# Gathering the rows of MoE units from normalised f32 rows instead of from two f32r halves, in a one-core decoder block

## The chip, the cores and the metric

The kernel runs on one core of one Trainium2 chip. The metric is the device time of one execution in microseconds. The kernel before was timed three times: 511.57, 513.31 and 513.35 us, median 513.31 us. The profile shown is of one more execution, which took 512.36 us.

## The reference, cut to what matters

The reference is one layer of a decoder for 256 tokens of 1024 channels: two sparse-attention mixers, then a mixture of 32 SwiGLU experts of which each token uses two, all under RMSNorm and adaLN modulation. The change lies between the second norm and the experts.

```python
h = rms_norm(x, g_norm2[l]) * (1.0 + sc2) + sh2
x = x + gt2 * hier_moe(h, ...)
...
# inside hier_moe; comb holds two weights other than zero per token
for e in range(N_EXPERTS):
    ye = (jax.nn.silu(hf @ w_expert_gate[e]) * (hf @ w_expert_up[e])) @ w_expert_down[e]
    out = out + comb[:, e:e + 1] * ye
```

A token's row needs to reach only the two experts that it chose. The kernel therefore gathers rows by a product with a matrix of zeros and ones.

## The kernel before, in words

Up to about 262 us of the span the kernel computes the mixers and `x1`, the residual stream in f32 (two row blocks `m` of 128 tokens). ScalarE then writes `x1n` (L995), which is `x1` times the reciprocal of its root mean square; the channels are stored by blocks. From `x1n` two more tiles are made. `x1hi` (L998, ScalarE) is the value rounded to f32r, a format that TensorE reads in one pass. `x1lo` (`low_rows`, L1492, VectorE) is what is left, also f32r. `x1n` and `x1lo` lie at the same address.

VectorE routes the tokens and writes `pick` (L1580): for 256 places it holds, per token, a one where the token goes and zeros elsewhere. A block of 256 places serves two units. The 32 experts are worked on in ten units (`MOE`): units 0 to 3 have two experts each with 64 places an expert, units 4 to 9 have four experts with 32 places each. So there are five blocks, `d` = 0 to 4, and block `d` serves units 2d and 2d+1.

A gather makes `xgT` of one block: for each of eight channel blocks `k`, the product of 128 channels of the rows with `pick`. It goes in four steps of two `k` each. The first two steps of block 0 are in `first_gathers` (L2117 to L2125, products recorded at L2123), all others in `gather` (L2127 to L2136, products recorded at L2135). ScalarE evicts steps 0 and 2, VectorE steps 1 and 3 (`xg_out`, L1013 and L1635), and both apply the modulation there. In `gather` a step is eight products: two `k`, two row blocks, high and low.

TensorE's order in unit `u` is written out in `rounds`: `gate_up(u)` (L2178), the turning of `pick` and its weights (L2253, L2257), half of the scatter of the unit before (L2225), one gather step for the next block, the other half of the scatter, the transposes of the activations (L2267), another gather step for the next block, and `down(u)` (L2195). The gate and up products, the down products and `x1n` are plain f32. Units 8 and 9 hold no gather. Each plain f32 product that is not a transpose appears in the trace as two TensorE instructions, each f32r product as one.

The weights of an expert are three transfers of 1 MB (gate, up, down), all issued by SyncE in the order of `stream` (L680). There are six slots for gate and up pairs and four for down weights. The gate and up pairs of later experts are issued (L643) when `gate_up(u)` has counted `gu_done`, the down weights (L647) when `down(u)` has counted `down_done`. In unit 0 the gate weights are issued already at `gate_first`, after the first half of `gate_up(0)`. The numbers of the experts after the sixth come from `order`, which VectorE writes after `ranking` (L1593).

Of the kernel before, what the change touches and what calls it, by code (L numbers as in the profile page):

```python
# [29 lines left out]
F32 = mybir.dt.float32  # L30
F32R = mybir.dt.float32r
I32 = mybir.dt.int32
ALU = mybir.AluOpType
ACT = mybir.ActivationFunctionType
AX = mybir.AxisListType.X

P = 128
D = 1024
S = 256
KD = D // P  # L40
M = S // P
# [149 lines left out]
def layer_kernel(nc, x, c, positions, w_ada, b_ada, g_norm1, w_in, g_kv_latent, w_kv_up, pe_cmp_k,  # L191
# [19 lines left out]
    def place(name, shape, dt, at):  # L211
        return nc.alloc_sbuf_tensor_at(name, shape, dt, offset=at)
# [108 lines left out]
    e = Map(keep.at)  # L321
# [5 lines left out]
    result_rows = e("result_rows", [P, M, D])  # L327
    e.at += 8192
    fifth = place("fifth", [P, 2, KD * CH], F32, fifth_at)
    x1hi = e("x1hi", [P, M, D], F32R)  # L330
    x1n = place("x1n", [P, M, D], F32, e.at)
    x1lo = e("x1lo", [P, M, D], F32R)
    gfbc = e("gfbc", [P, D])
    xgT = [e(f"xgT{n}", [P, KD, 2 * P]) for n in range(2)]
    pick = [e(f"pick{n}", [P, M, 2 * P], F32R) for n in range(2)]
# [35 lines left out]
    with ExitStack() as ctx:  # L371
        bank = [ctx.enter_context(nc.psum_tensor(f"bank{n}", [P, 512], F32)) for n in range(8)]

        def sem(name):
            return ctx.enter_context(nc.semaphore(name))
# [49 lines left out]
        unit_probs = sem("unit_probs")  # L425
        diag_ready = sem("diag_ready")
        rows_turned = sem("rows_turned")
        hi_ready = sem("hi_ready")
        lo_ready = sem("lo_ready")
        shift_ready = sem("shift_ready")  # L430
        y_ready = sem("y_ready")
        rt_shift = sem("rt_shift")
# [134 lines left out]
        def gathered(k, first=False):  # L567

            return bank[4 + k][:, 0:256] if first and k < 4 else bank[k // 2 % 2][:, k % 2 * 256:(k % 2 + 1) * 256]
# [33 lines left out]
        with nc.Block() as block:  # L603
# [158 lines left out]
            def _(act):  # L762
# [230 lines left out]
                act.wait_ge(rms_ready, 3)  # L993
                for m in range(M):
                    act.activation(by_blocks(x1n, m), by_rows(x1, m), ACT.Copy, scale=tiny[:, 4 + m:5 + m]).then_inc(rows_turned, 1)  # L995
                for m in range(M):
                    act.wait_ge(rows_turned, m + 1)
                    act.activation(x1hi[:, m, :], x1n[:, m, :], ACT.Copy).then_inc(hi_ready, 1)  # L998
                for n in range(2):
                    copy_out(f"gb{n + 2}", gt2bc[:, n * 512:n * 512 + 512], bank_of(f"gb{n + 2}")[:, :])  # L1000
                act.wait_ge(rt_shift, 1)
# [63 lines left out]
            def _(dve):  # L1065
# [420 lines left out]
                dve.wait_ge(rms_ready, 3)  # L1486
                drained(dve, "out3")

                def low_rows(m):

                    dve.wait_ge(hi_ready, m + 1)
                    dve.tensor_tensor(x1lo[:, m, :], x1n[:, m, :], x1hi[:, m, :].bitcast(F32), ALU.subtract).then_inc(lo_ready, 1)  # L1492

                drained(dve, "rsh")
                for m in range(M):
                    made(dve, f"rt{m}")
# [70 lines left out]
                def picks(d, r, source):  # L1567

                    first, _, width = MOE[2 * d]
                    n = 2 * P // width  # L1570

                    def of_places(which):
                        return source[:, :, which, first:first + n].unsqueeze(3).to_broadcast([P, M, n, width])

                    def columns(t):
                        return t[:, :, :].rearrange("p m (j s) -> p m j s", j=n)

                    buf = d % 2
                    slots = iota_slot[:, 0:width].unsqueeze(1).unsqueeze(1).to_broadcast([P, M, n, width])
                    dve.tensor_tensor(columns(pick[buf]), slots, of_places(0), ALU.is_equal).then_inc(pick_ready, 1)  # L1580
                    if source is table:
                        for m in range(M):
                            low_rows(m)
                        xg_out(0, 0, 0, first=True)
                        ranking()
                        xg_out(0, 1, 0)
                        ranked()
                        weights()
                        dve.wait_ge(comb_ready, 1)
                    dve.wait_ge(pick_ready, r * BLOCKS + d + 1)  # L1590
                    dve.tensor_tensor(columns(pickw[buf]), columns(pick[buf]).bitcast(F32), of_places(1), ALU.mult).then_inc(pickw_ready, 1)
# [150 lines left out]
            def _(pe):  # L1742
# [374 lines left out]
                def first_gathers():  # L2117

                    pe.wait_ge(pick_ready, 1)
                    for n, (src, ready, m) in enumerate((s, w, m) for s, w in ((x1hi, hi_ready), (x1lo, lo_ready)) for m in range(M)):  # L2120
                        pe.wait_ge(ready, m + 1)
                        for k in range(4):
                            ins = pe.matmul(gathered(k, True), src[:, m, k * P:(k + 1) * P], pick[0][:, m, :], start=(n == 0), stop=(n == 3))  # L2123
                            if n == 3 and k % 2 == 1:
                                ins.then_inc(xg_done, 1)  # L2125

                def gather(d, step, r):  # L2127

                    half = step % 2
                    pe.wait_ge(pick_ready, r * BLOCKS + d + 1)  # L2130
                    pe.wait_ge((xgT_act, xgT_dve)[half], 2 * (r * BLOCKS + d) + step // 2)
                    for j in range(2):
                        k = 2 * step + j
                        for n, (src, m) in enumerate(((s, m) for s in (x1hi, x1lo) for m in range(M))):
                            ins = pe.matmul(bank[half][:, j * 256:(j + 1) * 256], src[:, m, k * P:(k + 1) * P],  # L2135
                                            pick[d % 2][:, m, :], start=(n == 0), stop=(n == 3))  # L2136
                    ins.then_inc(xg_done, 1)

                def turn_table():
# [184 lines left out]
```

## Time and profile before

| What | Value |
|---|---|
| Median of three runs | 513.31 us |
| Profiled execution, its own time | 512.36 us |
| Its span | 510.6 us |
| TensorE busy | 432.8 us, 85% of the span |
| VectorE, ScalarE, GpSimd busy | 233.5, 166.1, 99.9 us |
| HBM read | 159.47 MB |
| Chain that ended last: TensorE, DMA, VectorE, ScalarE | 62%, 20%, 9%, 4% |

The shares of busy time are means over stages that differ. In the last part, from about 278 us on, the experts are computed: there the chain of waits goes through TensorE alone up to 346.5 us, and after that by turns through TensorE and the transfers of expert weights. All times below are microseconds from the start of the span. The end of a TensorE instruction in the trace is modelled, so the distance of two starts tells more of its cost than its duration.

### The profile page before, as it was taken

What the parts mean: (1) busy time and instruction counts of PE and PEld (TensorE: products, weight loads), DVE (VectorE), ACT (ScalarE), POOL (GpSimd) and SP (SyncE); (2) the same over time, 40 slices, a digit from 0 to 9 for tenths busy, and PEclk for the clock granted to TensorE, in tenths of its full rate; (3) what the DMA queues carried; (4) which work ended last, traced back from release to release, by engine and by line L of the source; (5) the groups of instructions that cost most, each with busy time, mean ns of one, the idle gap of its engine ahead of it and who ended that gap; (6) DMA issues with size and microseconds to landing.
All of it is one profiled execution on the core that took longest, in us unless ns stands there. A gap on an engine that the chain in (4) does not pass through costs nothing.

```text
span 510.6 us, 8695 instructions
## 1 busy us (share of the span) xinstructions
PE 432.8 (85%) x3467; PEld 301.1 (59%) x3467; DVE 233.5 (46%) x613; ACT 166.1 (33%) x317; POOL 99.9 (20%) x92
## 2 busy tenths in 40 slices
PE   1679999999999999899998999998646849666893
PEld 0359999987988876799997554444131413312231
DVE  1351360438596977377547555466043420313023
ACT  4054534553656555625175112112010100100103
POOL 3006998444343050001700000000000000000000
PEclk9969999999999999999999999999787977889788
DMA  7997974525839876943999889999999999998962
GB/s 285 413 333 235 348 247 166 171 79 169 324 93 366 294 288 282 346 149 137 418 419 388 323 324 382 406 402 388 424 425 422 423 422 420 425 404 331 424 240 87
DMA packets 53792, 161.14 MB, mean 316 GB/s; under 512 B 5770, under 2 KB 31475, under 8 KB 41715
## 3 DMA queue, kind: packets, MB, share of 16 engines
q1 hardware_dynamic: 53040, 159.44, 81.6%
q10 hardware_dynamic: 642, 1.08, 0.6%
q8 instruction: 29, 0.48, 0.4%
q14 instruction: 17, 0.13, 0.1%
q0 software_dynamic: 64, 0.02, 0.0%
HBM read 159.47 MB, written 1.05 MB: 314 GB/s over the span
## 4 chain that ended last, share of the span: by engine, by line
PE 62%; DMA 20%; DVE 9%; ACT 4%; SPq 2%; issue 2%; DVEq 0%
PE bank L1801 20%; PE bank L2178 16%; DMA ring<-in_w_expert_up_dram 6%; DMA extra<-in_w_expert_up_dram 6%; DMA ring<-in_w_ada_dram 5%; PE bank L2062 5%; PE bank L2195 5%; DMA fifth<-in_w_expert_up_dram 4%; ACT probs L904 3%; PE bank L1772 2%; PE bank L2135 2%; PE bank L2211 1%; PE bank L1902 1%; PE bank L2225 1%; SPq L643 1%
## 5 line engine op out<-in xcount | busy, mean ns | idle before, releaser
L538 POOL TENSOR_TENSOR ring_lo<-ring,whi 128x512 fp32r<-128x512 f32 x72 | 95.7, 1363 | 150.3 <-ACT whi L802 150.3
L2178 PE MATMUL bank<-ring,xgT 128*32 128x512 f32 (+2 forms) x352 | 82.2, 664 | 24.0 <-DMA ring<-in_w_expert_up_dram 11.9
L2178 PEld LDWEIGHTS bank<-ring,xgT 128*32 128x32 f32 (+1 forms) x352 | 25.6, 131 | 78.2 <-issue 76.3
L802 ACT ACTIVATE whi<-ring 128x2048 fp32r<-128x2048 f32 (+1 forms) x26 | 47.1, 1822 | 21.3 <-DMA ring<-in_w_in_dram 20.9
L2195 PE MATMUL bank<-ring,aT 128*32 128x512 f32 (+1 forms) x88 | 36.8, 694 | 17.9 <-DMA more<-in_w_expert_down_dram 17.2
L2178 PE MATMUL bank<-extra,xgT 128*32 128x512 f32 (+2 forms) x112 | 51.2, 615 | 0.0
L1673 DVE SCALAR_TENSOR_TENSOR thg<-thg,bank 128x256 f32<-128x256 f32 x10 | 4.2, 421 | 84.8 <-ACT thg L1028 84.8
L2178 PE MATMUL bank<-fifth,xgT 128*32 128x512 f32 (+1 forms) x80 | 42.6, 694 | 0.0
L1801 PE MATMUL bank<-whi,hThi 128*128 128x256 f32 (+1 forms) x144 | 41.0, 285 | 1.1 <-DVE hTlo L1159 1.1
L1801 PE MATMUL bank<-ring_lo,hThi 128*128 128x256 f32 (+1 forms) x144 | 40.7, 283 | 0.0
L1801 PE MATMUL bank<-whi,hTlo 128*128 128x256 f32 (+1 forms) x144 | 40.6, 282 | 0.0
L1028 ACT ACTIVATE thg<-bank 128x256 f32<-128x256 f32 x10 | 3.8, 383 | 103.5 <-PE bank L2178 103.5
L1801 PE MATMUL bank<-hThi,whi 128*128 128x256 f32 x128 | 36.9, 288 | 0.0
L1801 PE MATMUL bank<-hTlo,whi 128*128 128x256 f32 x128 | 36.2, 283 | 0.0
L1801 PE MATMUL bank<-hThi,ring_lo 128*128 128x256 f32 x128 | 36.2, 283 | 0.0
L1772 PE MATMUL bank<-ring,condB 128*32 128x256 f32 x384 | 26.4, 423 | 9.3 <-DMA ring<-in_w_ada_dram 5.7
L1695 DVE SCALAR_TENSOR_TENSOR y<-bank,yw,gt2bc 128x512 f32<-128x512 f32 x18 | 13.5, 751 | 43.3 <-PE bank L2195 43.3
L2195 PE MATMUL bank<-more,aT 128*32 128x512 f32 (+1 forms) x112 | 33.3, 750 | 0.0
L2195 PE MATMUL bank<-extra,aT 128*32 128x512 f32 (+1 forms) x56 | 33.3, 750 | 0.0
L2195 PEld LDWEIGHTS bank<-ring,aT 128*32 128x32 f32 (+1 forms) x88 | 8.3, 130 | 39.8 <-issue 39.3
L1035 ACT ACTIVATE yhi<-y 128x512 fp32r<-128x512 f32 x16 | 10.1, 630 | 62.9 <-DVE y L1695 62.9
L1801 PEld LDWEIGHTS bank<-whi,hThi 128*128 128x128 f32 x144 | 27.7, 192 | 1.7 <-DVE hTlo L1159 1.3
(364 smaller groups left out, 1005.0 us busy)
## 6 DMA issues: line engine op xcount, KB each, us to landing
ring<-in_w_ada_dram SPq DMA_DIRECT2D x24, 1024.0 KB, 9.6
ring<-in_w_expert_gate_dram SPq DMA_DIRECT2D x21, 1024.0 KB, 11.0
ring<-in_w_expert_up_dram SPq DMA_DIRECT2D x21, 1024.0 KB, 13.0
ring<-in_w_in_dram SPq DMA_DIRECT2D x16, 1024.0 KB, 10.9
more<-in_w_expert_down_dram SPq DMA_DIRECT2D x14, 1024.0 KB, 16.6
ring<-in_w_expert_down_dram SPq DMA_DIRECT2D x9, 1024.0 KB, 15.8
extra<-in_w_expert_down_dram SPq DMA_DIRECT2D x7, 1024.0 KB, 13.7
extra<-in_w_expert_gate_dram SPq DMA_DIRECT2D x6, 1024.0 KB, 10.1
```

The lines of the kernel that those rows point to most:

```text
L538: ins = eng.tensor_tensor(lo[:, w], chunk(kind, n)[:, w], hi[:, w].bitcast(F32), ALU.subtract)
L643: sp.dma_start(pair_slot(i)[:, q, :], w[number].rearrange("o (p k) n -> p (o k n)", p=P)).then_inc(pair_landed[i % DOUBLES], 16)
L802: act.activation(split_part(kind, n)[0][:, w], chunk(kind, n)[:, w], ACT.Copy).then_inc(first_hi if half == 0 else whi_ready, 1)
L904: ins = act.activation(p[:, h, 0:nk], p[:, h, 0:nk], ACT.Exp, bias=stats[:, so + 1, h:h + 1], accum_out=stats[:, so + 2, h:h + 1])
L1035: act.activation(yhi[:, s], y[:, s], ACT.Copy).then_inc(yhi_ready, 1)
L1695: dve.scalar_tensor_tensor(to[:, s], bank[4 + n][:, :], yw[u % 2][:, 0:1], gt2bc[:, s], ALU.mult, ALU.mult).then_inc(y_ready, 1)
L1772: ins = pe.matmul(b[32 * q:32 * q + 32, 0:CH], condB[:, k, :], w[:, k % 2, q * CH:(q + 1) * CH], start=(k == 0), stop=(k == KD - 1), tile_ ...
L1801: ins = pe.matmul(dst, stationary(k)[u], moving(k)[v], start=(k == 0 and j == 0), stop=(k == KD - 1 and j == 2))
L2062: ins = pe.matmul(b[:, n * S:(n + 1) * S], w[u][:, i, (t % 4) * P:(t % 4) * P + P], o[v][:, i, :], start=(i == 0 and j == 0), stop=(i == P ...
L2135: ins = pe.matmul(bank[half][:, j * 256:(j + 1) * 256], src[:, m, k * P:(k + 1) * P], pick[d % 2][:, m, :], start=(n == 0), stop=(n == 3))
L2178: ins = pe.matmul(bank[2 + pb][rows_of, part.start * FF:part.stop * FF], xgT[d % 2][:, k, pb * P + j * width:pb * P + (j + 1) * width], pa ...
L2195: ins = pe.matmul(bank[4 + half][rows_of, :], aT[u % 2][:, t, rows_of], down_slot(first + j)[:, t, half * 512:half * 512 + 512], start=(t ...
```

## The change

The two tiles of halves go. The gathers read `x1n` in plain f32 and view `pick` as plain f32 too. ScalarE's two copies and VectorE's two subtractions are gone, `x1n` has a place of its own, and the waits on `hi_ready` and `lo_ready` become waits on `rows_turned`. In `first_gathers` the loop over `k` is now the outer one, so that step 0 is complete before step 1 begins.

```diff
-    x1hi = e("x1hi", [P, M, D], F32R)
-    x1n = place("x1n", [P, M, D], F32, e.at)
-    x1lo = e("x1lo", [P, M, D], F32R)
+    e.at += 8192
+    x1n = e("x1n", [P, M, D])
...
-                for m in range(M):
-                    act.wait_ge(rows_turned, m + 1)
-                    act.activation(x1hi[:, m, :], x1n[:, m, :], ACT.Copy).then_inc(hi_ready, 1)
...
-                def low_rows(m):
-
-                    dve.wait_ge(hi_ready, m + 1)
-                    dve.tensor_tensor(x1lo[:, m, :], x1n[:, m, :], x1hi[:, m, :].bitcast(F32), ALU.subtract).then_inc(lo_ready, 1)
...
                     if source is table:
-                        for m in range(M):
-                            low_rows(m)
                         xg_out(0, 0, 0, first=True)
...
                     pe.wait_ge(pick_ready, 1)
-                    for n, (src, ready, m) in enumerate((s, w, m) for s, w in ((x1hi, hi_ready), (x1lo, lo_ready)) for m in range(M)):
-                        pe.wait_ge(ready, m + 1)
-                        for k in range(4):
-                            ins = pe.matmul(gathered(k, True), src[:, m, k * P:(k + 1) * P], pick[0][:, m, :], start=(n == 0), stop=(n == 3))
-                            if n == 3 and k % 2 == 1:
-                                ins.then_inc(xg_done, 1)
+                    for k in range(4):
+                        for m in range(M):
+                            pe.wait_ge(rows_turned, m + 1)
+                            ins = pe.matmul(gathered(k, True), x1n[:, m, k * P:(k + 1) * P], pick[0][:, m, :].bitcast(F32),
+                                            start=(m == 0), stop=(m == M - 1))
+                        if k % 2 == 1:
+                            ins.then_inc(xg_done, 1)
...
-                        for n, (src, m) in enumerate(((s, m) for s in (x1hi, x1lo) for m in range(M))):
-                            ins = pe.matmul(bank[half][:, j * 256:(j + 1) * 256], src[:, m, k * P:(k + 1) * P],
-                                            pick[d % 2][:, m, :], start=(n == 0), stop=(n == 3))
+                        for m in range(M):
+                            ins = pe.matmul(bank[half][:, j * 256:(j + 1) * 256], x1n[:, m, k * P:(k + 1) * P],
+                                            pick[d % 2][:, m, :].bitcast(F32), start=(m == 0), stop=(m == M - 1))
```

On TensorE at the gathers of block 0 the order of the program before is the following; the first four steps of the gather stand between the counting of tokens and the products that put the experts in order.

```order
1287 L1762 MATMUL bank<-ones,ident 128x128 x3
1288 L2123 MATMUL bank<-pick_155,x1hi 128x256 x8
1289 L2123 MATMUL bank<-pick_155,x1lo 128x256 x8
1290 L2135 MATMUL bank<-pick_155,x1hi 128x256 x2
1291 L2135 MATMUL bank<-pick_155,x1lo 128x256 x2
```

The same place after the change, with the line numbers of the changed file; the products of the third and fourth step follow one another without a break here, and the products that put the experts in order come next.

```order
1287 L1749 MATMUL bank<-ones,ident 128x128 x3
1288 L2110 MATMUL bank<-pick_153,x1n 128x256 x8
1289 L2123 MATMUL bank<-pick_153,x1n 128x256 x8
1290 L2145 MATMUL bank<-places,numbers 32x32
1291 L2146 MATMUL bank<-places,tokens 128x32
```

Sixteen products of the first two steps became eight, and sixteen of the other two became eight.

On TensorE inside unit 1 the program before has, between the gate and up products and the down products:

```order
1359 L2225 MATMUL bank<-ylo,putT_159 128x512
1360 L2135 MATMUL bank<-pick_156,x1hi 128x256 x2
1361 L2135 MATMUL bank<-pick_156,x1lo 128x256 x2
1362 L2135 MATMUL bank<-pick_156,x1hi 128x256 x2
1363 L2135 MATMUL bank<-pick_156,x1lo 128x256 x2
1364 L2225 MATMUL bank<-yhi,putT_159 128x512
```

After the change the same stretch, here up to the second gather step of the unit and the down products (L2183), reads:

```order
1345 L2213 MATMUL bank<-ylo,putT_157 128x512
1346 L2123 MATMUL bank<-pick_154,x1n 128x256 x4
1347 L2213 MATMUL bank<-yhi,putT_157 128x512
1348 L2213 MATMUL bank<-ylo,putT_157 128x512
1349 L2213 MATMUL bank<-yhi,putT_157 128x512
1350 L2213 MATMUL bank<-ylo,putT_157 128x512
1351 L2255 MATMUL bank<-ident,act_rows 128x128 x2
1352 L2123 MATMUL bank<-pick_154,x1n 128x256 x4
1353 L2183 MATMUL bank<-more_190,aT_164 64x512
```

Each gather step has four products where it had eight; its neighbours stand as before.

## Rows read from the trace of the kernel before

**Rows 1.** The page's 40 slices of 12.8 us: DMA share in tenths, GB/s.

```profile
DMA  7997974525839876943999889999999999998962
GB/s 285 413 333 235 348 247 166 171 79 169 324 93 366 294 288 282 346 149 137 418 419 388 323 324 382 406 402 388 424 425 422 423 422 420 425 404 331 424 240 87
```

**Rows 2.** The chain of waits, 287 to 474 us: start us, us, what.

```profile
287.20 1.05 PE bank L2135 x8
...
293.05 6.87 PE bank L2178 x32
...
303.97 0.95 PE bank L2135 x8
...
308.52 6.87 PE bank L2178 x32
...
339.47 7.05 PE bank L2178 x64
...
348.47 13.34 DMA ring<-in_w_expert_up_dram
...
361.95 9.40 PE bank L2178 x64
...
462.48 10.77 DMA extra<-in_w_expert_up_dram
```

**Rows 3.** Windows of 1 us: PE busy (instructions), PEclk, DMA share, GB/s.

```profile
281.00:282.00 1.00, 1.00 (x10) 1.00 0.00 0
300.00:301.00 1.00, 1.00 (x8) 1.00 0.04 16
317.00:318.00 1.00, 1.00 (x10) 1.00 0.55 164
346.00:347.00 1.00, 1.00 (x14) 1.00 1.01 426
461.00:462.00 1.00, 1.00 (x9) 1.00 0.02 8
```

**Rows 4.** TensorE's timeline at the first gathers: start us, us, engine, line, operation, idle.

```profile
271.83 1.20 PE L2123 MATMUL bank<-pick,x1hi 128*128 128x256 f32 x8
272.86 0.64 PE L2123 MATMUL bank<-pick,x1lo 128*128 128x256 f32 x4
273.84 0.74 PE L2123 MATMUL bank<-pick,x1lo 128*128 128x256 f32 x4 [0.34 <-DVE x1lo L1492]
275.55 0.47 PE L2135 MATMUL bank<-pick,x1hi 128*128 128x256 f32 x2 [0.97 <-ACT xgT L1013]
...
277.63 0.24 PE L2157 MATMUL bank<-places,numbers 32*32 32x32 f32 x2
```

**Rows 5.** ScalarE's timeline at the removed copies.

```profile
264.23 3.91 ACT L995 ACTIVATE x1n<-x,tiny 128x1024 f32<-128x1024 f32 x2
267.95 1.99 ACT L998 ACTIVATE x1hi<-x1n 128x1024 fp32r<-128x1024 f32 x2
```

**Rows 6.** VectorE's timeline at the removed subtractions.

```profile
271.44 2.35 DVE L1492 TENSOR_TENSOR x1lo<-x1n,x1hi 128x1024 fp32r<-128x1024 f32 x2
```

**Rows 7.** The chain of waits at an f32 product with 128x128 weights, 512 columns.

```profile
100.22 3.44 PE bank L1864 x8
```

**Rows 8.** TensorE's products of f32, 256 columns wide, two at a time.

```profile
156.92 2.00 PE L1937 MATMUL bank<-ksT,qbT 64*128 64x256 f32 x16
```

**Rows 9.** The weight loads of these products.

```profile
156.92 1.60 PEld L1937 LDWEIGHTS bank<-ksT,qbT 64*128 64x128 f32 x16 [0.17 <-issue]
```

**Rows 10.** SyncE's timeline: issue of two batches of gate and up weights.

```profile
346.68 0.33 SPq L643 DMA_DIRECT2D ring<-in_w_expert_gate_dram  x1
...
461.05 0.33 SPq L643 DMA_DIRECT2D ring<-in_w_expert_gate_dram  x1
```

**Rows 11.** TensorE's waits from 278 us: line, waited for, us in total, times, longest.

```profile
PE bank L2195 <- DMA more<-in_w_expert_down_dram: 17.2, 3, 6.4
```

More of the change, by code:

```diff
@@ L427, in layer_kernel @@
         rows_turned = sem("rows_turned")
-        hi_ready = sem("hi_ready")
-        lo_ready = sem("lo_ready")
         shift_ready = sem("shift_ready")
```

## The prediction

> **What bounds the kernel now.** I read the page's slices first, then the chain of waits from the first gather on, then one-microsecond windows, and last the timelines of the engines around the places that the change touches.
>
> In the slices the reader is to see that the transfers run at 420 GB/s and over from slice 28 on (counted from 0, so from 358 us), but not before: slices 21 to 27 hold 388, 323, 324, 382, 406, 402 and 388 [rows 1]. So the stage of the experts has two halves. In the first the transfers have gaps, in the second, up to about 458 us, they have none.
>
> The chain says who makes the gaps. Up to 346.5 us it lies on TensorE without a break: `gate_up(1)` starts at 293.05, `gate_up(2)` at 308.52, and `gate_up(4)` at 339.47 [rows 2]. A unit of two experts therefore takes 15.47 us of TensorE (308.52 - 293.05). Its six transfers of 1.05 MB take 15.0 us at 420 GB/s, so TensorE is the slower of the two by a hair, and the queue runs dry once a unit. The windows show this: the transfers stand at 0 GB/s at 281 us, 16 at 300 and 164 at 317 [rows 3]. At 346.5 `gate_up(4)` ends and SyncE issues four pairs at once [rows 10]. From there the chain goes by turns through transfers (13.34 us) and gate and up products (9.40 us) [rows 2]. A unit of four experts is 12.6 MB, 30 us, and TensorE waits: 17.2 us in three waits for down weights alone, the longest 6.4 us [rows 11].
>
> So before 346.5 us a microsecond added to TensorE moves the issue of later weights, and after it a microsecond on TensorE is covered by waits.
>
> **The halves that go.** ScalarE loses 1.99 us behind `x1n` [rows 5]. VectorE loses 2.35 us of subtractions [rows 6]. In the chain this mattered at one place: the last four low products of the first gathers waited 0.34 us for `x1lo`, and then the eviction of step 0 came so late that TensorE stood another 0.97 us before the third step [rows 4]. Both stalls go. `x1n` is ready at 268.1 us [rows 5], well before `pick` allows the first product at 271.83 [rows 4], so the wait that takes their place costs nothing. Router steps of VectorE do not read these tiles.
>
> **The price of a product.** An f32r product of 256 columns costs 0.119 us: a step of eight takes 0.95 us [rows 2]. No f32 product of the new form, full array and 256 columns, stands in the trace. Two rows bound it. The f32 product with 128x128 weights and 512 columns, whose weights change with each product, took 3.44 us for eight instructions, 0.43 us each, so 0.215 us for 256 columns [rows 7]. Products of 256 columns on 64 rows, two at a time, took 2.00 us for sixteen instructions, so at most 0.25 us for a pair, the last one's tail included [rows 8]. An f32 product is two instructions. I take 0.215 us each, 0.43 us a product, against 0.238 us for the high and low pair that it replaces. Below, the bound is the f32r price of 0.119 us for an instruction, as if width alone counted. Above, it is 0.315 us: 0.215 us plus one weight load of 0.10 us laid bare (1.60 us for sixteen loads) [rows 9]. I choose 0.215 because both rows agree on it and the sixteen loads of rows 9 ran beside the products of rows 8.
>
> The weight loads are the one thing that could break this. In rows 8 and 9 sixteen loads fitted under sixteen products of half the rows. The Trainium skill (TensorE: Matmul & The Clock Gate, section "Weight-path perf modes — Fast Weight Load (FWL) and DoubleRow") says that the fast way of loading weights is used with 128 columns of weights and only when the type is not FP32. By that rule the new gathers could lose it, and their loads of 128x128 under 256 columns might show; no row here has that form. This is the fourth rival below, whose price comes from rows 9.
>
> **The start.** Before, from the first product at 271.83 to `put_in_order` at 277.63 the gathers of block 0 took 5.80 us, stalls included [rows 4]. Now they are 16 products, 32 instructions: 32 x 0.215 = 6.88 us. Their evictions do not stop them: step 0 is complete after 3.44 / 2 = 1.72 us, its eviction of about 1 us ends long before the third step wants the bank at 3.44 us. Start: +1.1 us. Behind TensorE, VectorE's ranking begins about 1 us later, since it follows the eviction of step 1 in VectorE's order. That moves `order` and the combining weights along, but by no more than TensorE itself moves, so nothing new waits for them.
>
> **The units.** Units 0 to 3 hold two gather steps each, all on the unbroken chain, between `gate_up` and `down`. A step is 8 x 0.215 = 1.72 us against 0.95 us; the first of unit 0 took 1.05 us, where the extra 0.1 us is a changeover that stays [rows 2]. So 8 x 0.77 = 6.2 us. Both triggers of SyncE move along: `down_done` of a unit and all that comes after. The eight steps of units 4 to 7 cost the same on TensorE, 1.5 us a unit, but lie before waits of up to 6.9 us for weights (the transfer that ended the wait in [rows 2] and those of rows 11). They cost nothing, as long as the queue holds the next weights; if that cover were gone they would add up to 6.2 us. The end of `gate_up(4)`, and with it the issue of four pairs, moves by 1.1 + 6.2 = 7.3 us.
>
> **What the queue gives back.** In the run before, the queue was not empty when that batch was issued: it moved 426 GB/s in the window of 346 us [rows 3]. The first transfer was issued at 346.68 [rows 10] and the fourth landed at 348.47 + 13.34 = 361.81 [rows 2], 15.13 us later. The batch at 461.05 [rows 10] met an empty queue, 8 GB/s in its window [rows 3], and its fourth transfer landed at 462.48 + 10.77 = 473.25 [rows 2], 12.20 us after the first issue. So 2.9 us of the wait at 346 us were backlog. After the change a unit takes 17.0 us of TensorE against 15.0 us of transfers, so the queue is empty at each trigger and the fourth transfer lands 12.2 us after the issue. Of the 7.3 us, 2.9 us are given back: 4.4 us remain. From there to the end the transfers and the last units follow in the same order and at the same distances.
>
> **Sum.** 512.36 + 4.4 = 516.8 us for an execution like the profiled one. The median of the runs shown is 0.95 us above it: 513.31 + 4.4 = 517.7 us, 0.86% slower. The forecast's own range goes from 516 us (the queue gives back a microsecond and a half more) to 519.5 us (0.23 us an instruction: 32 of the start and 64 of units 0 to 3 make 96 x 0.015 = 1.4 us more).
>
> **Rivals.**
> First, nothing is given back: the 15.13 us were not backlog but the pace of transfers issued in that stage, and all 7.3 us reach the end, 520.6 us. For it speaks that the transfers of that stage are slower than 420 GB/s in the slices [rows 1]; against it the full rate at 346 us, before the new batch could flow. Chance 0.12.
> Second, the stream of weights is the bound throughout and hides nearly all: 0 to 2 us, 514 us. For it speaks that transfers and TensorE are within 0.5 us of each other per unit; against it the dry queue at 281, 300 and 317 us [rows 3]. Chance 0.13.
> Third, the other side: an f32 instruction of 256 columns costs 0.119 us, as the f32r one. Then a step costs what it did, and the start of 32 x 0.119 = 3.8 us plus an eviction latency of 0.2 us saves 1.8 us of stalls: 511.5 us. Rows 7 and 8 speak against it; it decides below 0.18 us an instruction for the start (5.80 / 32). Chance 0.04.
> Fourth, the weight loads show: 0.315 us an instruction. The start costs 32 x 0.315 - 5.80 = 4.3 us, the eight steps 8 x (2.52 - 0.95) = 12.6 us, less 2.9: 14 us, 527 us. Chance 0.04.
>
> **How the numbers follow.** The forecast has 0.67, the rivals 0.12, 0.13, 0.04 and 0.04. I name 517.7 us. The range of 515.0 to 521.0 us holds the forecast and the first rival and leaves out most of the others. A time within 0.5% of before, 2.6 us, can't be told from no change: that is up to 515.9 us. Faster by more has 0.02: the third rival gives 1.8 us, which lies inside the bound, and only its far edge lies outside. Within it has 0.18 (the rest of the third, nearly all of the second, and the lower edge of the forecast), slower 0.80.
>
> **What would show it.** In the changed trace: eight TensorE instructions a gather step, 1.72 us in the chain; `put_in_order` 6.9 us after the first product; the end of `gate_up(4)` near 353.8 us; zero or near zero GB/s just before each trigger in units 0 to 4; the fourth transfer of the batch landing 12.2 us after its first issue; `gate_up(5)` near 366.4 us, and all later units at the old distances. The forecast is wrong if the steps cost other than 1.72 us, if transfers after 358 us show gaps that they had not, or if `gate_up(5)` has not moved by 4 to 5 us.

## The result, and the profile after

The changed kernel took 519.85 us (median of four runs, 516.05 to 522.04) against 513.33 us for the kernel before (four runs, 511.57 to 515.21): a ratio of 1.0112, 95% interval 1.0073 to 1.015. Six more runs of it, made beside the experiments, gave 517.15 us against 513.37 us, a ratio of 1.0075, interval 1.005 to 1.01. A ratio here is an estimate from the runs of both kernels, not the quotient of the two medians. The change makes the kernel slower by about 1%. Two slow executions, one of 1052.33 us among the 23 of the kernel before that stand beside the first experiments and one of 527.85 us of the filled kernel before, count in no ratio. The profiled execution of the changed kernel took 516.05 us, with a span of 514.2 us; that of before took 512.36 us, with a span of 510.6 us.

The page of the changed kernel, the two rows of slices that answer to [rows 1] (DMA share in tenths, GB/s):

```profile
DMA  7997975625749876935997889999999999997972
GB/s 286 411 328 247 349 228 169 187 80 178 290 122 364 302 290 251 374 104 192 422 418 318 328 298 366 379 398 354 424 424 421 421 423 421 424 421 307 425 305 87
```

Slices 21 to 27, counted from 0, hold 318, 328, 298, 366, 379, 398 and 354 GB/s, where before they held 388, 323, 324, 382, 406, 402 and 388. Slices 28 to 34 hold 420 to 425 GB/s in both kernels. So the transfers lose time in the first half of the experts' stage, as in the forecast.

The chain of waits of the changed kernel from unit 0 to `gate_up(5)` answers to [rows 2] (L2123 is a gather step, L2166 gate and up products, L2213 the scatter):

```profile
288.41 1.83 PE bank L2123 x8
...
295.78 6.87 PE bank L2166 x32
...
304.39 1.73 PE bank L2123 x8
306.12 0.92 PE bank L2213 x4
...
312.57 6.87 PE bank L2166 x32
...
346.17 7.05 PE bank L2166 x64
...
355.17 11.22 DMA ring<-in_w_expert_up_dram
...
366.52 5.64 PE bank L2166 x33
```

A gather step takes 1.73 us, where it took 0.95 us; the first one in unit 0 takes 1.83 us instead of 1.05 us. A unit takes 16.79 us (312.57 - 295.78) instead of 15.47 us. `gate_up(4)` starts at 346.17 instead of 339.47, and `gate_up(5)` at 366.52 instead of 361.95.

One-microsecond windows of the changed kernel, as in [rows 3] (PE busy, PEclk, DMA share, GB/s):

```profile
282.00:283.00 1.00, 1.00 (x11) 1.00 0.00 0
295.00:296.00 1.00, 1.00 (x6) 1.00 0.16 57
302.00:303.00 1.00, 1.00 (x9) 1.00 0.38 156
318.00:319.00 1.00, 1.00 (x8) 1.00 1.04 442
335.00:336.00 1.00, 1.00 (x6) 1.00 1.07 451
353.00:354.00 1.00, 1.00 (x11) 1.00 0.41 164
354.00:355.00 1.00, 1.00 (x6) 1.00 0.88 139
```

The transfers stand at 0 GB/s in the three windows from 281 to 284 us, ahead of the issue at 283.23 us; before, only the window of 281 us was at 0. Ahead of the next gate weights, issued at 302.83 us, they run nearly dry (57 GB/s from 302.40 us on). Ahead of the issues at 319.63 and 336.42 us they do not: the windows of 318 and 335 us hold 442 and 451 GB/s. At 353 us, when the batch of four pairs is issued, the queue is already at 164 GB/s; before it moved 426 GB/s at that place.

TensorE's timeline of the changed kernel at the gathers of block 0, as in [rows 4]:

```profile
271.84 3.62 PE L2110 MATMUL bank<-pick,x1n 128*128 128x256 f32 x16
275.30 3.62 PE L2123 MATMUL bank<-pick,x1n 128*128 128x256 f32 x16
278.85 0.24 PE L2145 MATMUL bank<-places,numbers 32*32 32x32 f32 x2
```

The 32 instructions run without a gap, and the products that order the experts start 7.01 us after the first gather (278.85 - 271.84) instead of 5.80 us. Both stalls that stood there are gone, and the start is later all the same.

The issue of the first transfer of the batch, on SyncE's timeline of the changed kernel, answers to [rows 10]:

```profile
353.38 0.33 SPq L640 DMA_DIRECT2D ring<-in_w_expert_gate_dram  x1
```

Its fourth transfer landed at 355.17 + 11.22 = 366.39, 13.01 us after this row, where it had been 15.13 us before.

### The profile page after: what moved, and what is told of

Same layout as the page of the kernel before. It is cut to its first block, busy times and chain, and to the rows that moved or that the text cites. A ratio compares the mean times of both kernels' runs of the same rounds, so it can differ in the third digit from the quotient of the medians.

```text
span 514.2 us, 8691 instructions
## 1 busy us (share of the span) xinstructions
PE 443.5 (86%) x3467; PEld 310.9 (60%) x3467; DVE 232.4 (45%) x611; ACT 164.1 (32%) x315; POOL 99.9 (19%) x92
## 3 DMA queue, kind: packets, MB, share of 16 engines
HBM read 159.47 MB, written 1.05 MB: 312 GB/s over the span
## 4 chain that ended last, share of the span: by engine, by line
PE 60%; DMA 21%; DVE 8%; SPq 4%; ACT 4%; issue 2%; DVEq 0%
PE bank L1788 20%; PE bank L2166 14%; DMA ring<-in_w_expert_up_dram 6%; PE bank L2049 5%; DMA ring<-in_w_ada_dram 4%; DMA extra<-in_w_expert_up_dram 4%; DMA fifth<-in_w_expert_up_dram 4%; DMA ring<-in_w_expert_down_dram 4%; PE bank L2123 3%; PE bank L2183 3%; ACT probs L901 3%; PE bank L1759 2%; PE bank L1889 1%; SPq L640 1%; DVE probs L1289 1%
## 5 line engine op out<-in xcount | busy, mean ns | idle before, releaser
L2166 PE MATMUL bank<-ring,xgT 128*32 128x512 f32 (+2 forms) x352 | 80.8, 655 | 21.1 <-DMA extra<-in_w_expert_up_dram 9.2
L2166 PEld LDWEIGHTS bank<-ring,xgT 128*32 128x32 f32 (+1 forms) x352 | 25.0, 130 | 74.6 <-issue 72.6
L2166 PE MATMUL bank<-extra,xgT 128*32 128x512 f32 (+2 forms) x112 | 50.4, 607 | 0.0
L2183 PE MATMUL bank<-ring,aT 128*32 128x512 f32 (+1 forms) x88 | 35.0, 668 | 15.6 <-DMA more<-in_w_expert_down_dram 15.0
L2166 PE MATMUL bank<-fifth,xgT 128*32 128x512 f32 (+1 forms) x80 | 40.8, 669 | 0.0
L2123 PE MATMUL bank<-pick,x1n 128*128 128x256 f32 x144 | 33.9, 380 | 0.0
L2183 PE MATMUL bank<-more,aT 128*32 128x512 f32 (+1 forms) x112 | 31.2, 709 | 0.0
L2183 PE MATMUL bank<-extra,aT 128*32 128x512 f32 (+1 forms) x56 | 31.2, 710 | 0.0
L2183 PEld LDWEIGHTS bank<-ring,aT 128*32 128x32 f32 (+1 forms) x88 | 7.8, 125 | 37.3 <-issue 35.9
```

The costliest lines, as they stand in the source:

```text
L2123: ins = pe.matmul(bank[half][:, j * 256:(j + 1) * 256], x1n[:, m, k * P:(k + 1) * P], pick[d % 2][:, m, :].bitcast(F32), start=(m == 0), s ...
L2166: ins = pe.matmul(bank[2 + pb][rows_of, part.start * FF:part.stop * FF], xgT[d % 2][:, k, pb * P + j * width:pb * P + (j + 1) * width], pa ...
L2183: ins = pe.matmul(bank[4 + half][rows_of, :], aT[u % 2][:, t, rows_of], down_slot(first + j)[:, t, half * 512:half * 512 + 512], start=(t ...
```

## The experiments

All compare with the kernel before on the same chip. Executions differ by a few microseconds in where the first gather falls, so the places below are counted from the start of the first gather product of the same profile: 271.83 us before, where `gate_up(4)` starts at 67.64 us and `gate_up(5)` at 90.12 us after it. Each kernel has one profile in the table. Where the work on TensorE up to `gate_up(4)` is the same, that place repeats within 0.02 us (67.64, 67.66, 67.63; 74.33, 74.33, 74.32), and `gate_up(5)` within 0.6 us (90.12, 90.39, 89.83; 94.68, 95.25, 94.91). Differences at `gate_up(5)` below 0.6 us therefore say little. Except for the start alone, whose edit is shown against the changed kernel, the edits up to the first step in f32 are shown against the kernel before. The kernels that read only `x1hi`, or the rows rounded to f32r, in some blocks leave the low part of those rows out.

| Kernel | `gate_up(4)` | `gate_up(5)` | Ratio of times | 95% interval |
|---|---|---|---|---|
| before | 67.64 | 90.12 | 1 | |
| changed, first profile | 74.33 | 94.68 | 1.0112 | 1.0073 to 1.015 |
| changed, again | 74.33 | 95.25 | 1.0075 | 1.005 to 1.01 |
| start alone | 68.85 | 91.11 | 1.002 | 1.0003 to 1.0037 |
| units 0 to 3 alone | 73.11 | 94.62 | 1.0072 | 1.0046 to 1.0097 |
| units 4 to 7 alone | 67.66 | 90.39 | 0.9997 | 0.9972 to 1.0021 |
| f32r steps twice in unit 0 | 69.50 | 92.03 | 1.0032 | 1.0012 to 1.0051 |
| f32r steps twice in unit 3 | 69.35 | 90.99 | 1.0013 | 0.9996 to 1.003 |
| high half alone, units 0 to 3 | 67.25 | 89.30 | 0.9982 | 0.9963 to 1.0001 |
| first step in f32 | 67.34 | 90.41 | 0.9982 | 0.9962 to 1.0002 |
| before, filled | 67.63 | 89.83 | 0.9966 | 0.9937 to 0.9996 |
| changed, filled | 74.32 | 94.91 | 1.0071 | 1.0047 to 1.0096 |
| first step in f32, filled | 67.36 | 89.56 | 0.9967 | 0.9933 to 1.0001 |

**The changed kernel again**, with no edit.

> The changed kernel once more, on the same chip as the three kernels that undo parts of it. Its profiled execution ended 3.7 us above the profiled one of before, but the median of its four runs 6.5 us above. Theory A (delay on TensorE up to the end of gate_up(4), less what the queue gives back) expects gate_up(5) 4 to 5 us later than in the kernel before, and the median 4.4 us over it, with the rest of the 6.5 us a matter of which gate_up and down products fall into cold clock. Rival B (products of f32 cost something lasting, such as a lower clock in the units of four experts too) expects 6 us or more again, with gate_up(5) at the same place and the rest lost between 366 and 480 us.

Measured: 517.15 us, six runs from 516.56 to 518.98, and `gate_up(5)` at 95.25. The distance to the kernel before is 3.8 us here, not 6.5 us. The trigger, 74.33, is the same to the hundredth. So the part on TensorE repeats, and the high median of the first four runs did not.

**The start alone.**

```diff
-    x1n = e("x1n", [P, M, D])
+    x1n = e("x1n", [P, M, D], F32R)
...
+                        if d == 0:
...
+                        else:
+                            for again in range(2):
+                                for m in range(M):
+                                    ins = pe.matmul(bank[half][:, j * 256:(j + 1) * 256], x1n[:, m, k * P:(k + 1) * P],
+                                                    pick[d % 2][:, m, :], start=(m == 0), stop=(m == M - 1))
```

> f32 products only in the gathers of block 0, and no copies for the halves; the later gathers take f32r products at the old price, eight a step, which read the rows rounded to f32r twice, so the low part is left out. Theory A: the start costs 1.2 us, every trigger moves by 1.2 us together with the backlog, so gate_up(5) moves by 1.2 us and the end too: 514.5 us. Rival C (the queue's 2.9 us of backlog swallow any small delay): no change, 513.3 us.

Measured: 514.46 us (twelve runs), 1.1 us over the 513.37 us beside it; `gate_up(4)` 1.21 us later and `gate_up(5)` 0.99 us later. The delay of the start goes through, within the scatter at `gate_up(5)`. Rival C, a queue that swallows any small delay, falls here.

**Units 0 to 3 alone.**

```diff
-                        for n, (src, m) in enumerate(((s, m) for s in (x1hi, x1lo) for m in range(M))):
-                            ins = pe.matmul(bank[half][:, j * 256:(j + 1) * 256], src[:, m, k * P:(k + 1) * P],
-                                            pick[d % 2][:, m, :], start=(n == 0), stop=(n == 3))
+                        if d in (1, 2):
+                            for m in range(M):
+                                ins = pe.matmul(bank[half][:, j * 256:(j + 1) * 256], x1hi[:, m, k * P:(k + 1) * P].bitcast(F32),
+                                                pick[d % 2][:, m, :].bitcast(F32), start=(m == 0), stop=(m == M - 1))
+                        else:
...
```

> f32 products only in the gather steps inside units 0 to 3 (blocks 1 and 2), reading the high half as f32, so the low part of those rows is left out; the start and all copies as before. Theory A: eight steps of 0.78 us more, less 0.2 us a unit that the second half of the scatter no longer waits, move the end of gate_up(4) by 5.5 us, the queue gives back about 2.2 to 2.9 us, gate_up(5) moves by 3 us: 516.5 us. Rival B: these units and units 4 to 7 share the cost evenly, 3 us each.

The first product of the first gather in this profile, and the chain at `gate_up(4)` and `gate_up(5)`:

```profile
274.00 1.20 PE L2123 MATMUL bank<-pick,x1hi 128*128 128x256 f32 x8
```

```profile
347.11 7.05 PE bank L2183 x64
...
368.62 8.52 PE bank L2183 x64
```

`gate_up(4)` starts 347.11 - 274.00 = 73.11 us after the first gather, 5.47 us later than before, as expected. `gate_up(5)` starts 4.50 us later, where 3 us was expected: the queue gave back 1.0 us, not 2.2 to 2.9. The median is 517.55 us, 4.2 us over before, as much as the whole change cost in the six runs beside it (3.8 us). With the 1.1 us of the start alone the two parts sum to 5.3 us, more than the whole; the intervals are too wide to say whether that is more than scatter.

**Units 4 to 7 alone**: the same edit with `d in (3, 4)`.

> f32 products only in the gather steps inside units 4 to 7 (blocks 3 and 4), reading the high half as f32; all else as before. Theory A: the same 0.78 us a step on TensorE, all before waits for weights: gate_up(5) where it was, the end where it was, 513.3 us. Rival B: half of what the whole change costs, 516 us.

```profile
273.70 1.20 PE L2123 MATMUL bank<-pick,x1hi 128*128 128x256 f32 x8
```

```profile
341.36 7.05 PE bank L2183 x64
...
364.09 9.85 PE bank L2183 x64
```

`gate_up(4)` starts at 67.66 and `gate_up(5)` at 90.39 after the first gather, within 0.3 us of where they were, and the median is 513.17 us against 513.37. Eight gather steps of 0.78 us more cost nothing that can be measured (interval 0.9972 to 1.0021), since TensorE waits for weights in each of these units. Rival B, a cost of f32 that sits everywhere, falls.

**The same TensorE time without any f32, in unit 0 and in unit 3.** In one kernel the two gather steps inside unit 0 are done twice in f32r, in the other, with (2, 1) in the condition, those inside unit 3.

```diff
+                        for again in range(2 if (d, step // 2) == (1, 0) else 1):
                             for n, (src, m) in enumerate(((s, m) for s in (x1hi, x1lo) for m in range(M))):
...
```

> The kernel before, but the two gather steps inside unit 0 are done twice in f32r, so unit 0 has 1.9 us more of TensorE and nothing in f32 changed. Theory A (what counts is where on TensorE the time stands): all triggers after unit 0 move by 1.9 us, and the backlog moves along; gate_up(4) 1.9 us later, gate_up(5) 1.5 to 1.9 us later, median 515 us. Rival D (the 2.9 us of slack before gate_up(5) take any delay up to their size): gate_up(5) and the end unchanged.

> The kernel before, but the two gather steps inside unit 3 are done twice in f32r: the same 1.9 us, three units later. Only down(3) and what follows is late, so only one issue of two down weights and the batch at the end of gate_up(4) move. Theory A: the queue has up to 2.9 us of backlog at that batch and swallows most: gate_up(4) 1.9 us later, gate_up(5) 0 to 0.6 us later, median 513.5 us. Rival E (nothing is ever given back but by chance): the same as the run with unit 0, 1.9 us at the end.

The profile of the kernel with unit 3 doubled:

```profile
275.03 1.19 PE L2123 MATMUL bank<-pick,x1hi 128*128 128x256 f32 x8
```

```profile
344.38 7.05 PE bank L2179 x64
...
366.02 8.62 PE bank L2179 x64
```

With unit 0 doubled `gate_up(4)` is 1.86 us later and `gate_up(5)` 1.91 us later, median 514.82 us against 513.38. With unit 3 doubled `gate_up(4)` is 1.71 us later and `gate_up(5)` 0.87 us later, median 514.45 us, interval of the ratio down to 0.9996. So it is not the type that costs but TensorE's time, and its place. From the issue of the batch behind `gate_up(4)` to the landing of its fourth transfer it is 15.17 us with unit 0 doubled, as before (15.13), and 14.28 us with unit 3 doubled. Put in early, the delay moves every later trigger, the backlog moves along, and it arrives whole at `gate_up(5)`; put in behind the trigger of unit 3, it meets a queue that still has work, and about half of it is swallowed. This rests on the traces: the medians, 1.4 and 1.1 us over before, do not tell the two places apart. The theory had the sign, not the size: I had expected 0 to 0.6 us.

**The other direction: the high half alone in units 0 to 3.**

```diff
-                        for n, (src, m) in enumerate(((s, m) for s in (x1hi, x1lo) for m in range(M))):
+                        halves = (x1hi,) if d in (1, 2) else (x1hi, x1lo)
+                        for n, (src, m) in enumerate(((s, m) for s in halves for m in range(M))):
...
```

> The kernel before, but the gather steps inside units 0 to 3 take only the high half (four f32r products a step, the low part of those rows left out): eight steps cost 0.48 instead of 0.95 us. Theory A: a unit takes 14.5 us of TensorE, below the 15.0 us of its transfers, so gate_up(4) comes up to 3.8 us earlier but the queue takes over as the bound: gate_up(5) 0.5 to 2 us earlier, median 511.3 to 512.8 us. Rival F (TensorE alone sets this stage): 3.8 us earlier at both, median 509.5 us.

Measured: 512.60 us, ratio 0.9982. But `gate_up(4)` starts only 0.39 us earlier, not up to 3.8 us. The chain of this kernel through unit 1 shows why (L2179 gate and up, L2196 down, L1645 VectorE's addition of the scatter):

```profile
293.16 6.89 PE bank L2179 x32
...
301.88 0.61 DVE x L1645
...
303.30 1.29 DVE x L1645 x2
...
304.97 3.65 PE bank L2196 x16
308.63 6.89 PE bank L2179 x32
```

The unit takes 15.47 us (308.63 - 293.16), to the hundredth what it took before. TensorE's timeline of the same stretch shows what it now waits for, in brackets:

```profile
302.53 0.50 PE L2226 MATMUL bank<-yhi,putT 128*128 128x512 f32 x1 [0.28 <-DVE x L1645]
...
304.97 3.65 PE L2196 MATMUL bank<-more,aT 128*64 128x512 f32 x16 [0.43 <-DVE aT L1685]
```

The 0.94 us taken out of the unit's two gather steps came back as waits for VectorE, 0.28 and 0.43 us of it in these two rows: for the additions that free the banks of the scatter, and for the activations ahead of the down products. In the kernel before the gather steps just covered VectorE's work. Both theories of this run missed that. That the median and `gate_up(5)`, 0.82 us earlier, lie where the first theory put them is luck, since its reason, the transfers, is not what the trace shows.

**The first step alone in f32.** Here `x1n` lies apart from `x1lo`, and the first step of the first gather reads it in f32 without waiting for the halves.

```diff
...
+                    for k in range(2):
+                        for m in range(M):
+                            pe.wait_ge(rows_turned, m + 1)
+                            ins = pe.matmul(gathered(k, True), x1n[:, m, k * P:(k + 1) * P], pick[0][:, m, :].bitcast(F32),
+                                            start=(m == 0), stop=(m == M - 1))
+                    ins.then_inc(xg_done, 1)
...
-                        for k in range(4):
+                        for k in range(2, 4):
...
```

> The kernel before with x1n in a place of its own and only the first step of the first gather in f32 from x1n (eight instructions, 1.72 us), the second step and all others with the two f32r halves. The first step then does not wait for x1lo, its eviction begins at about 273.7 instead of 274.4, and the third step about 0.7 us earlier; products that order the experts follow 0.7 us earlier. Theory A: gate_up(4), gate_up(5) and the end 0.7 us earlier: 512.7 us, hardly to be told in the median but plain in the trace. Rival G: VectorE's subtractions, now with nobody waiting for them at once, push its eviction of the second step and the ranking back, and nothing is won.

TensorE's timeline at the third step and at the products that order the experts:

```profile
277.06 0.47 PE L2140 MATMUL bank<-pick,x1hi 128*128 128x256 f32 x2 [0.26 <-ACT xgT L1013]
...
279.47 0.24 PE L2162 MATMUL bank<-places,numbers 32*32 32x32 f32 x2 [0.27 <-DVE places L1610]
```

The wait for the eviction shrank from 0.97 to 0.26 us, but a new wait of 0.27 us for VectorE's `places` stands behind it. `gate_up(4)` starts 0.30 us earlier, not 0.7, and `gate_up(5)` is not earlier at all (90.41 against 90.12). Rival G holds for about half at `gate_up(4)`, and behind it nothing of the gain can be seen. The median, 513.17 us against 513.38, can't tell it from no change.

**Filling the idle time near the end.** This came from the profiles rather than from the change. The chain of the kernel before near the end, with `gate_up(8)`, `gate_up(9)` and the last products:

```profile
452.27 8.62 PE bank L2178 x64
...
473.39 10.00 PE bank L2178 x64
...
498.56 3.65 PE bank L2211 x8
```

`gate_up(9)` takes 10.00 us for the 64 instructions that take `gate_up(4)` 7.05 us [rows 2]. Windows of the kernel before around its start (PE busy, PEclk, DMA share, GB/s) give the reason:

```profile
471.00:472.00 1.00, 0.00 (x0) 1.00 0.97 410
474.00:475.00 1.00, 1.00 (x8) 0.50 1.03 434
478.00:479.00 1.00, 1.00 (x8) 0.50 1.02 418
```

TensorE did nothing in the window of 471 us, and in those of 474 and 478 us its products ran at a granted clock of 0.50, that is 1.2 GHz. `stay_warm` issues small products of two constant tiles, 128 columns wide, whose results nobody reads. The three kernels get this edit, ahead of the waits for weights in `gate_up(8)`, `gate_up(9)` and `down(7)` and ahead of the transposes of unit 9, on before, on the changed kernel, and on the one with the first step in f32:

```diff
+                    if u >= TAIL:
+                        stay_warm(bank[2 + pb], 14)
...
+                    if u == TAIL - 1:
+                        stay_warm(bank[4], 14)
...
+                        if u == TAIL + 1:
+                            stay_warm(bank[4], 4)
```

> The kernel before with idle TensorE time near the end filled by small products whose results nobody reads: 14 ahead of the down products of unit 7, 14 each ahead of the gate and up products of units 8 and 9, 4 ahead of the transposes of unit 9. Every profile so far had 1.2 GHz in gate_up(8) or gate_up(9), which took 8.6 to 10.0 us instead of the 7.05 us of gate_up(4). Theory A (the end of gate_up(8) triggers the last transfers, 33.7 us later the last of them lands, and TensorE ends 14 us behind it): gate_up(8) and gate_up(9) take 7.1 us, the issue behind gate_up(8) comes 1.6 us earlier, the end 3 to 4 us earlier: 509.5 to 510.5 us. Rival H: the fillers outlast the waits or the clock falls all the same, and nothing is won or up to 1 us lost.

> The changed kernel with the same fillers. Theory A: the cost of the change in units 0 to 3 stands as before, so this one is 3 to 5 us above the filled kernel before, near 514 us, with less spread between executions if the spread comes from which products at the end fall into the low clock. Rival I: the change costs nothing once the end is at full clock.

> The filled kernel before, with the first step of the first gather in f32 as in the mixed start, which started gate_up(4) 0.3 us earlier. Theory A: 0 to 0.5 us below the filled kernel before. Rival: no difference or worse.

The chain of the filled kernel before at `gate_up(8)` and `gate_up(9)`:

```profile
455.57 7.11 PE bank L2180 x64
...
476.57 8.57 PE bank L2180 x64
```

And the chain of the filled changed kernel, with `gate_up(8)` and the transfer that ends the wait ahead of its last down products:

```profile
459.84 8.80 PE bank L2168 x64
...
484.00 18.36 DMA ring<-in_w_expert_down_dram
```

The filled kernel before took 511.89 us against 513.44, ratio 0.9966, interval 0.9937 to 0.9996: faster, but by 1.5 us and not 3 to 4. In its profile `gate_up(8)` ran in 7.11 us and `gate_up(9)` still in 8.57 us, with 2.46 us of idle time left ahead of it. The filled changed kernel took 517.79 us, where near 514 us was expected: its ratio is 1.0071, where without filling it was 1.0075, so no gain shows, and in its profile the low clock still fell on `gate_up(8)`, 8.80 us. Nor is its spread smaller (515.11 to 519.25 us, against 516.56 to 518.98 us in the six runs without filling). Rival I falls: between the two filled kernels the distance is 1.0071 against 0.9966, about 1%, as without filling. The third took 511.30 us with nearly the same ratio as the first. The filled kernel before is faster than both kernels of this document, by 0.3% against the one before, with an interval that only just leaves 1 out.

## Why the prediction was right or wrong

The forecast was 517.7 us and slower; the first four runs gave 519.85 us, the next six 517.15 us, both inside the range of 515 to 521 us. The direction and the place of the cost were right. That the forecast at `gate_up(5)` came out so close is in part luck, since two of its terms were wrong in opposite directions. Its steps:

- **The price of a product.** Right. 1.73 us a step against 1.72 us forecast, 0.215 us an instruction. The weight loads of 128x128 f32 under 256 columns do not show, so the fourth rival is out: the first 16 instructions of the gathers of block 0 took 3.46 us (275.30 - 271.84), with nothing between them. The Trainium skill (TensorE: Matmul & The Clock Gate, section "Weight-path perf modes — Fast Weight Load (FWL) and DoubleRow") says that the fast way of loading weights is used only when the type is not FP32. Whether it was off here no run shows; a cost of it does not show at this width.
- **The start.** +1.21 us at the ordering products (7.01 - 5.80) against +1.1 us. The run with the start alone shows the same 1.21 us at `gate_up(4)`.
- **The units.** Mis-sized a little. Eight steps of 0.78 us are 6.2 us, but units 0 to 3 alone moved the trigger by 5.47 us. The rest is in the second half of the scatter: 0.92 us in the chain where it had been 1.12 us. In unit 1 of the kernel before, the two additions of VectorE that free the banks end at 302.96 us, and the third product of this half starts at 303.01 us; in the changed kernel they end at 305.69 us, ahead of its first product at 305.77 us. So before, TensorE waited there for VectorE's additions, and with the longer gather step ahead of it they are done in time. The forecast had counted TensorE's row without what its neighbours wait for: 7.3 us at `gate_up(4)` became 6.7 us.
- **Units 4 to 7 cost nothing.** Right, by the run with those alone.
- **What the queue gives back.** The term that was mis-sized most. I took 2.9 us from 15.13 against 12.20 us. The fourth transfer landed 13.01 us after the first issue, so 2.1 us were given back in this profile, 1.6 us in the second, and 1.0 us with units 0 to 3 alone. The step that failed is that the queue would be empty at each trigger, with the batch landing as the one at 461 us did. The windows between the first issue and the landing of the fourth transfer show it, first the changed kernel, then its second profile, then the kernel before at 461 and at 346 us (same columns as [rows 3]):

```profile
353.38:366.39 13.01, 9.70 (x64) 1.00 0.95 377
```

```profile
353.52:367.08 13.56, 9.71 (x64) 1.00 0.99 402
```

```profile
461.05:473.25 12.20, 6.81 (x24) 0.97 0.92 370
346.68:361.81 15.13, 8.41 (x64) 0.93 1.00 394
```

  The four transfers are 4.2 MB each time, but these stretches moved 4.9, 5.5, 4.5 and 6.0 MB: the longer the stretch, the more of other transfers it held. So the batch at 353 us was not slower than the one at 461 us; a part of the backlog was still there. In the second profile the window of 353 us still holds 385 GB/s, where the first holds 164. Rates near zero had been forecast ahead of every trigger, and the windows show them only ahead of the gate weights issued at 283.23 and 302.83 us. The forecast had priced the six transfers of a unit at 420 GB/s, 15.0 us. From 302.83 to 353.38 us the changed kernel moved 372 GB/s at a DMA share of 0.95, and at that rate they take 16.9 us (an estimate), no less than TensorE's 16.8 us a unit. Why the rate is lower in that stage stays open. The two errors, 0.6 us too much delay and 0.8 us too much given back, nearly cancel: `gate_up(5)` moved by 4.6 us, where 4.4 us was forecast.
- **From there to the end at the same distances.** Right only roughly. From `gate_up(5)` to `gate_up(8)` it is 90.32 us before, 90.11 us in the first profile of the changed kernel and 90.91 us in the second. The chain of the changed kernel near the end is another one:

```profile
456.63 9.73 PE bank L2166 x64
...
481.60 18.59 DMA ring<-in_w_expert_down_dram
...
500.24 1.92 PE bank L2183 x16
```

  Before, the end followed `gate_up(9)` at the low clock through TensorE; after the change it follows the last down weights, which land at 481.60 + 18.59 = 500.19 us. But this need not be the change's doing: of the nine profiles of kernels without it in units 0 to 3, five (units 4 to 7 alone, unit 3 doubled, the high half alone, and both with the first step in f32) end through the last down weights too. The profiled execution of the changed kernel had more of its end at full clock (mean granted clock 0.91 from 471 to 491 us, where it was 0.74 before), which fits that its span grew by 3.6 us although `gate_up(5)` was 4.6 us late. Single executions of the changed kernel differ by 6 us (516.05 to 522.04), and one batch of gate and up products costs between 7.05 and 10.00 us by the clock it meets. That the two runs near 522 us met more of the low clock is likely by their mean granted clock (0.927 and 0.934, against 0.949 and 0.945 of the two shorter ones), but no profile of them exists, so it is not shown.
- **The sums.** The upper end of the forecast's own range was added wrongly: 517.7 + 1.4 is 519.1 us, not 519.5. And [rows 1] does not hold 420 GB/s in every slice from 28 on: slices 35 and 36 hold 404 and 331.
- **The rivals.** The first, nothing given back, is refuted by the traces. The second, transfers bound throughout, is refuted for added work; the run with the high half alone comes near to it for removed work, but with VectorE as the reason, not the transfers. The third, an f32 instruction at the price of f32r, fails at 0.215 us.

## What to carry to other kernels

Splitting an operand into two f32r halves paid here, where the halves are made once and used five times, once for each block: two f32r instructions of 256 columns cost 0.238 us on TensorE and one f32 product 0.43 us, while the copies for the halves lay beside other work for the most part. Before pricing a change on one engine, ask which engine stands just behind it: here the same gather steps cost 1.3 us a unit when lengthened by 1.56 us and gained nothing in units 1 to 3 when halved, since VectorE's chain was as long. And where work feeds a queue, count what is late at the trigger, not at the product: about the same 1.9 us reached `gate_up(5)` whole from unit 0 and by half from unit 3, and eight longer steps in units 4 to 7 cost nothing that could be measured. Look also at whether the queue is empty at that trigger before taking its backlog off in full.

## What the runs showed of the hardware

The same 64 instructions of `gate_up` take from 7.05 us to 10.00 us within one execution of the kernel before, by the granted clock that they meet. These 2.95 us are more than the start of the change costs. The idle time just ahead does not tell alone which clock it will be. With 3.08 us of it `gate_up(8)` of the filled changed kernel took 8.80 us; with 1.42 us, that of the filled kernel before took 7.11 us. But `gate_up(5)` of the filled changed kernel, ahead of which nothing is filled, waited longer and still took 7.11 us, at a granted clock of 1.00 throughout:

```profile
369.69 0.59 PE L2168 MATMUL bank<-ring,xgT 128*32 128x512 f32 x1 [3.67 <-DMA ring<-in_w_expert_up_dram]
```

```profile
369.69 7.11 PE bank L2168 x64
```

In the first profile of the changed kernel the same wait was 3.45 us, and `gate_up(5)` took 8.71 us. So shorter waits ahead of a batch are no safe way to the full clock, which fits that filling gave 0.3% on one kernel and nothing on the other.
